# Where the sums over picked rows stand among the query projections, and when the gate exponentials run

### What is the reference?

```python
def chunk(xc):                                  # 128 tokens
    q = (xc @ w_pq).reshape(P_CHUNK, P_HEADS, 2, P_DK // 2)
    s = jnp.einsum('thpd,hpkd->thpk', q, sub_keys)
    s_top, i_top = lax.top_k(s, P_TOPK)
    cand = s_top[..., 0, :, None] + s_top[..., 1, None, :]
    best, ci = lax.top_k(cand.reshape(P_CHUNK, P_HEADS, P_TOPK * P_TOPK), P_TOPK)
    e1 = jnp.take_along_axis(i_top[..., 0, :], ci // P_TOPK, axis=-1)
    e2 = jnp.take_along_axis(i_top[..., 1, :], ci % P_TOPK, axis=-1)
    expert = e1 * N_KEYS + e2
    gate = jax.nn.softmax(best.astype(jnp.float32), axis=-1).astype(xc.dtype)
    act = jax.nn.gelu(jnp.einsum('thkd,td->thk', u_tab[expert], xc), approximate=False)
    return jnp.einsum('thk,thkd->td', gate * act, v_tab[expert])
```

### What was edited?

Sums no longer stand in groups behind a column tile. From half-slot 11 on (counted as 2(2m + j) + half, where a half is 4 of the 8 matmuls of a column half), one or two sums stand behind each half-slot, alternately, which makes 31 sums among the projections where there were 15; the first is behind column tile 2. ScalarE's weighings follow the same plan. The scores of tile m come behind tile m itself, and not in the middle of tile m + 1 (tile 1 stays where it was). The exponential of a unit's gates stands ahead of the weighing of the first dot that follows the unit's best sums in VectorE's program, where it stood ahead of the weighing of the first dot behind the place of the norm.

```diff
-SUMS_AFTER = {4: 3, 5: 4, 6: 4, 7: 4}
+FIRST_SUM = 11
...
-def dots_before(u):
-    at = sum(slots(i) for i in range(1, u + 1))
-    return DOTS_AT[at + NORM_PLACE - 1] if u + 1 < len(UNITS) else DOTS_AT[-1]
+def dots_at_best(u):
+    if u == 0:
+        return 0
+    return DOTS_AT[sum(slots(i) for i in range(1, u)) + 3 * UNITS[u][2]]
+
+
+def sums_after(m, j, half):
+    n = 2 * (2 * m + j) + half - FIRST_SUM
+    return 0 if n < 0 else 1 + n % 2
...
-            def plain(ps, wt, f, src, after, step, frees):
+            def plain(ps, wt, f, src, after, step, frees, between=None):
                 for k in range(K):
+                    if between and k == K // 2:
+                        between()
...
-            summed = 0
+            summed = itertools.count()
+
+            def sums(m, j, half):
+                for _ in range(sums_after(m, j, half)):
+                    add_rows(next(summed))
+
             for m in range(8):
                 ps = tile(TILE[f"pq{m}"])
                 for j in range(2):
                     c = 2 * m + j
+                    if m == 2 and j:
+                        scores(1)
+                    last = plain(ps[:, j * T:(j + 1) * T], use(STREAM["w_pq"] + c // 4), c % 4, hT,
+                                 h_part if c == 0 else None, 1, 1 if c % 4 == 0 else 0, lambda: sums(m, j, 0))
+                    if j:
+                        last.then_inc(tile_ready, 1)
+                    if m == 0 and j:
+                        by_rows(0)
+                        pe.wait_ge(in_keys, 16)
+                        scores(0)
+                    sums(m, j, 1)
                     if m > 1 and j:
-                        scores(m - 1)
-                    last = plain(ps[:, j * T:(j + 1) * T], use(STREAM["w_pq"] + c // 4), c % 4, hT,
-                                 h_part if c == 0 else None, 1, 1 if c % 4 == 0 else 0)
-                last.then_inc(tile_ready, 1)
-                if m == 0:
-                    by_rows(0)
-                    pe.wait_ge(in_keys, 16)
-                    scores(0)
-                if m == 7:
-                    scores(7)
-                for _ in range(SUMS_AFTER.get(m, 0)):
-                    add_rows(summed)
-                    summed += 1
-            for q in range(summed, PICKED - 1):
+                        scores(m)
+            for q in range(next(summed), PICKED - 1):
...
-                    if q == dots_before(u):
+                    if q == dots_at_best(u):
                         gates_exp(u)
...
-            summed = 0
+            summed = itertools.count()
+
+            def weighs(m, j, half):
+                for _ in range(sums_after(m, j, half)):
+                    weigh(next(summed))
+
             for m in range(8):
-                if m > 1:
-                    scores_out(m - 1)
+                for half in range(2):
+                    weighs(m, 0, half)
+                if m == 2:
+                    scores_out(1)
+                weighs(m, 1, 0)
                 ps = take(TILE[f"pq{m}"])
                 fn(flat(qpT[:, 2 * m:2 * m + 2, :]), ps[:, :], ACT.Copy).then_inc(tile_free["act"], 1)
                 if m == 0:
                     scores_out(0)
                 if m == 1:
                     gates_exp(0)
-                if m == 7:
-                    scores_out(7)
-                for _ in range(SUMS_AFTER.get(m, 0)):
-                    weigh(summed)
-                    summed += 1
+                weighs(m, 1, 1)
+                if m > 1:
+                    scores_out(m)
...
-            for q in range(summed, PICKED):
+            for q in range(next(summed), PICKED):
                 weigh(q)
```

### What did one profiled run look like?

One profiled execution on the slowest core, in us unless ns is written; L12 is line 12 of the kernel. 1 busy time (PEld: TensorE's weight loads), 2 busy tenths in 40 slices (PEclk: granted clock), 3 DMA queues, 4 the chain that ended last, 5 costly groups with the idle time before them and its releaser, 6 DMA issues.

```text
span 1577.0 us, 19427 instructions
## 1 busy us (share of the span) xinstructions
PE 1302.9 (83%) x7412; PEld 736.0 (47%) x7412; DVE 867.2 (55%) x2078; ACT 536.3 (34%) x1062; POOL 438.6 (28%) x357
## 2 busy tenths in 40 slices
PE   6999999999876655566666777669999999899997
PEld 4888766697641111111111111117778987455544
DVE  2699675555568888874444444444537533321213
ACT  2344364431233333332322222224575501212112
POOL 0556400171223343333333333320526400000000
PEclk9999999999996777776666566669999999999999
DMA  9557521053769999999999999996232247799994
GB/s 383 205 230 300 204 95 66 18 223 131 303 253 423 421 421 421 421 421 421 421 422 421 421 421 421 421 374 265 74 140 108 108 180 303 298 428 427 427 428 205
DMA packets 53085, 476.00 MB, mean 302 GB/s; under 512 B 6144, under 2 KB 6784, under 8 KB 7552
## 3 DMA queue, kind: packets, MB, share of 16 engines
q0 software_dynamic: 36864, 268.45, 41.2%
q1 hardware_dynamic: 14832, 203.46, 32.2%
q10 hardware_dynamic: 1296, 2.84, 0.5%
HBM read 473.68 MB, written 1.05 MB: 301 GB/s over the span
## 4 chain that ended last, share of the span: by engine, by line
PE 52%; DMA 32%; DVE 8%; ACT 5%; issue 2%; POOL 1%; SPq 0%; DVEq 0%; ACTq 0%
DMA arena<-in_uv,pick 27%; PE psD L633 15%; PE psD L706 6%; PE psD L1130 6%; PE psD L838 4%; PE psY L881 4%; PE psD L711 3%; PE psD L1139 3%; DVE arena L1936 3%; ACT arena L1253 3%; DMA ring<-in_w_in 2%; DMA arena<-in_experts 2%; PE psY L814 2%; ACT L1253 1%; DMA ring<-in_w_mod 1%
## 5 line engine op out<-in xcount | busy, mean ns | idle before, releaser
L881 PE MATMUL psY<-arena 64*64 64x512 f32 x2048 | 406.3, 895 | 220.6 <-ACT arena L1253 213.2
L1669 POOL DMA_INDIRECT arena<-in_uv,pick x256 | 240.0, 937 | 454.7 <-PE psY L881 403.4
L881 PEld LDWEIGHTS psY<-arena 64*64 64x64 f32 x2048 | 74.1, 175 | 548.4 <-ACT arena L1253 512.8
L1936 DVE CUSTOM_DVE_ANT_0 arena<-arena,psD 128x1024 f32<-128x1024 f32 x128 | 156.3, 1221 | 162.7 <-DMA arena<-in_uv,pick 162.7
L1253 ACT ACTIVATE arena<-arena,pick 128x64 f32<-128x64 f32 x256 | 88.7, 346 | 387.0 <-DVE pick L1936 366.3
L1253 ACT ACTIVATE arena<-psD 64x512 f32<-64x512 f32 (+4 forms) x128 | 68.2, 538 | 330.8 <-PE psD L633 109.6
L1936 DVE CUSTOM_DVE_ANT_0 arena<-arena,psY 128x1024 f32<-128x1024 f32 x128 | 153.6, 1214 | 47.2 <-DMA arena<-in_uv,pick 44.7
L1253 ACT ACTIVATE arena<-arena 128x64 f32<-128x64 f32 (+4 forms) x300 | 116.0, 387 | 17.2 <-DVE arena L2293 3.8
L633 PE MATMUL psD<-arena 128*128 128x256 f32 (+4 forms) x352 | 90.7, 399 | 1.4 <-DVE arena L2057 0.7
L1776 DVE SCALAR_TENSOR_TENSOR psY<-arena,pick,psY 128x256 f32<-128x256 f32 x224 | 89.2, 484 | 0.0
L1253 ACT ACT_TABLE_LOAD x58 | 74.4, 1283 | 23.8 <-DVE pick L1936 21.1
(11 more groups left out here) (373 smaller groups left out, 2299.2 us busy)
## 6 DMA issues: line engine op xcount, KB each, us to landing
arena<-in_experts SPq DMA_DIRECT2D x30, 2048.0 KB, 19.5
ring<-in_w_in SPq DMA_DIRECT2D x18, 2048.0 KB, 9.5
ring<-in_experts SPq DMA_DIRECT2D x18, 2048.0 KB, 17.7
ring<-in_w_mod SPq DMA_DIRECT2D x12, 2048.0 KB, 8.8
ring<-in_w_pq SPq DMA_DIRECT2D x4, 2048.0 KB, 8.1
ring<-in_w_out SPq DMA_DIRECT2D x3, 2048.0 KB, 7.9
ring<-in_w_pw SPq DMA_DIRECT2D x2, 2048.0 KB, 8.1
ring<-in_w_o SPq DMA_DIRECT2D x2, 2048.0 KB, 13.0
```

Of the source, the lines that this page charges most:

```text
L881: last = nc.tensor.matmul(y_of[t][at:at + HALF_P, i * 512:(i + 1) * 512], diag[rows, q % DIAGS, :], seats[q % SEATS][rows, D + c * 512:D + ...
L1669: nc.gpsimd.indirect_dma_start(seats[q % SEATS], None, w["uv"], bass.IndirectOffsetOnAxis(index[:, q:q + 1], 0)).then_inc(gathered[q % SEA ...
L1936: nc.vector.tensor_tensor_reduce(u_row, u_row, rows_of[t], 1.0, 0.0, ALU.mult, ALU.add, dots[:, q:q + 1]).then_inc(dot_done, 1)
```

### How fast was the old version?

| | |
|---|---|
| median of 3 runs | 1579.39 us (1578.77 to 1581.85) |
| the profiled execution's own time | 1578.79 us |
| its span in the profile | 1577.0 us |
| PE busy | 1302.9 us (83%) |
| DVE busy | 867.2 us (55%) |
| ACT busy | 536.3 us (34%) |
| POOL busy | 438.6 us (28%) |
| chain that ended last | PE 52%, DMA 32%, DVE 8%, ACT 5% |
| gathers (queue q0) | 36,864 packets, 268.45 MB, 41.2% of the 16 DMA engines' span |

### What did the forecast say?

It took the DMA engines as the bound from 480 us until the gathers end; of 21.4 us of earlier holes 5 to 6 us stay, so 1579.4 - 16 = 1563.4 us; predicted 1563.5 us, range 1557.5 to 1573 us.

### Faster or slower?

Faster: a run takes 1.4% less time than it did.

| | before | after |
|---|---|---|
| median of 4 runs | 1580.62 us (1578.77 to 1582.38) | 1560.32 us (1557.02 to 1562.65) |
| the profiled execution's own time, and its span | 1578.79 us, 1577.0 us | 1562.65 us, 1560.8 us |
| first gather starts | 387.95 us | 393.00 us |
| first projection behind the stage starts | 1070.16 us | 1053.81 us |
| stage between the two | 682.2 us | 660.8 us |

The ratio of after to before is 0.986, with a 95% interval of 0.9844 to 0.9876: 20.3 us by the medians. The two profiled executions differ by 16.2 us only, because the one of after reached the first gather 5.05 us later. So these 5.05 us are put down to the execution and not to the change.

The account below looks back on a forecast made before the run.

Parts of the forecast that it names:

- two waits: Between 400 and 480 us: GpSimd waits 59.4 us for sums that free seats, VectorE 17.3 us at one gate norm.
- a stop of VectorE of 17.3 us at a gate norm: Unit 1's exponential stands behind nine weighings tied to projections; running it ahead of weighing 1 removes the 17.3 us.
- The first sum was to run 13 us earlier: Moved to tile 2, the first sum runs at about 400 us instead of 413 us, 13 us earlier.
- TensorE was to stall 7 us ahead of it: TensorE stalls some 7 us ahead of tile 3, where it is not the bound.
- 21.4 us: DMA engines' idle time between 400 and 480 us, 4.2 + 5.0 + 7.4 + 4.8 us, as the ceiling of the gain.
- 5 to 6 us of that to stay: Of the 21.4 us of DMA holes between 400 and 480 us, 5 to 6 us remain after the change.
- the wait for scores 3: New stall: scores 3 stand behind sum 6 with no dot in reserve, so VectorE stands about 5 us.
- The projections were to end 20 us later: TensorE ends its projections some 20 us later, and nothing behind them is urgent.
- The sums were to come every 2.3 us: One sum per 2.3 us or so of projection and sums, so TensorE about keeps the gathers' pace.
- The other side: Sums, dots and scores wait in a ring, 5 us at each of tiles 3 to 7; about 1583 us, slower chance 0.08.

### Why was the prediction right, and where a step of it missed?

**The cause.** The change shortened the kernel by 20.3 us because it filled the DMA engines in the first 100 us of the gathers. Each of the 256 gathers moves 1.05 MB, and over 460 us of the stage all kernels move 421 GB/s, so the stage is the time of its bytes plus what its start falls short of that pace. This shortfall fell from 26.8 to 5.7 us, and the stage (from the first gather to the first projection behind it) from 682.2 to 660.8 us. In six kernels with shortfalls from 3.3 to 26.8 us, the stage less its shortfall was 655.3 us within 0.6 us. That shows where the time was; what filled the start is shown by kernels with a part of the change.

**Right: what held the gathers.** The prediction named two waits: seats (the buffers of the gathers) that came free late because the sums over the gathered rows started late, and a stop of VectorE of 17.3 us at a gate norm (the gates of one unit divided by their sum), because ScalarE's exponential for it stood behind weighings that are tied to the projections (ten of them, where the prediction counted nine). Both were real. The first sum was to run 13 us earlier, and stands 10.6 us behind the first gather where it stood 25.0 us, which is 14.5 us earlier; TensorE was to stall 7 us ahead of it, and stalled 5.8 us; no wait at the gate norm is left between 388 and 480 us. What each part is worth can be read in steps:

- The exponentials alone at their new places: 1577.01 us, 2.7 less than the kernel before beside it (1579.73 us), and a shortfall of 22.9 us.
- The sums spread over the projections as well, but the first one still behind tile 4: 1567.84 us, another 9.2 less, and a shortfall of 11.4 us.
- The first sum behind tile 2, which is the change: 1560.32 us, another 7.5 less, and a shortfall of 5.7 us. This step also puts 31 sums among the projections in place of 19.

The sums are the main part. With them moved and the exponentials at their old places the kernel took 1566.11 us, 13.6 less than before. The two parts help each other: 13.6 and 2.7 us one by one, but 20.3 us together (19.4 against the runs of the kernel before beside which the parts were measured). At its old place, the exponential of unit 2 lands behind the copy of query tile 6 once the sums have moved. VectorE then stands 7.2 us for it, TensorE 7.0 us for a dot that comes behind it, and one stretch of 20 us moves only 252 GB/s. The second step also moves the scores of each tile behind that tile; no run has that move alone.

**Missed: the size of the holes.** The prediction took 21.4 us as all that could be had between 400 and 480 us, from DMA shares of 0.79, 0.75, 0.63 and 0.76, and expected 5 to 6 us of that to stay, hence 16 us; it was 20.3 us. The term that was sized wrongly is the 21.4 us. The same rows gave 314, 281, 235 and 290 GB/s, which is 107 + 140 + 186 + 131 = 564 GB/s below the full pace, or 26.8 us in stretches of 20 us; and 26.8 - 5.7 = 21.1 us. Of the difference, 0.8 us is that the full pace reads as a share of 1.01 and not 1.00; the rest is that a share overstates what is moved: 0.75 went with 281 GB/s, which is 0.67 of 421. That 5.7 us stayed where 5 to 6 us were expected is in part luck. The prediction counted in shares, and in shares 21.6 us were missing in the first 100 us of the gathers before and 1.2 us after. Bytes are the better measure here: with the shares in their place, the stage less its shortfall scatters over the six kernels from 658.0 to 661.0 us, where bytes leave 654.7 to 655.9 us.

**Sized wrongly: the wait for scores 3.** As a new stall, the prediction had VectorE stand 5 us for scores 3 behind the seventh sum. It stood 8.6 us, and the DMA engines moved 420 GB/s in the stretch around it. The pace fell later, to 372 and 391 GB/s in the next two stretches. With the scores of each tile ahead of the sum behind its last half, VectorE stood 5.2 us, the 16th gather was issued 3.6 us earlier, these stretches moved 421 and 412 GB/s, and the shortfall was 3.3 us. The kernel took 1557.53 us, which the intervals do not tell from the change. So the wait may cost 2 to 3 us, later than where it stands; that is not shown. The projections were to end 20 us later and ended 27 us later (counted from the first gather), with nothing behind them urgent: from the end of the stage to the end of the program it is 506.8 us before and 507.0 us after. The sums were to come every 2.3 us and came every 2.8 us from the seventh to the 31st, which is slower than the gathers' 2.5 us; the stretches of 372 to 393 GB/s lie there, and they are 5.1 of the 5.7 us left.

**The other side did not come.** The way to a slower kernel was a ring of sums, dots and scores that costs 5 us at each of tiles 3 to 7, 25 us in all. VectorE did wait for ScalarE three times between 388 and 480 us, 14.5 us in all, but the whole shortfall that stayed is 5.7 us.

**The full pace and the table load.** Over 460 us of the gather stage each of the six traces moves 421 GB/s. By the Trainium skill, Perfetto Trace Analysis, section "Roofline", a trn2 core that is the only active one is bounded by its 16 DMA engines, at about 435 GB/s in aggregate; the traces agree, 3% below that figure. In the kernel after, the table load for the first moved exponential takes 1.28 us, the exponential 0.21 us and the load back 1.28 us, from 408.23 to 411.03 us without a gap. By the Trainium skill, ScalarE: Activation LUTs, section "What ACT_TABLE_LOAD costs", a load is 1283 ns with a drain of some 1380 ns beside it, 2.66 us in all; the load agrees, and the drain is not to be seen in this place, where a switch there and back takes 2.8 us with the exponential in it.

### What carries over to other kernels?

Where a stage ends in a long stretch at full DMA pace, its length is the bytes plus what its start falls short of that pace: sum that shortfall from GB/s and not from the busy share, and look for what keeps buffers from coming free in it. Here, work that frees a buffer did best spread in small pieces between the work that is not urgent (9.2 us) and started early (7.5 us), and the side tasks of its chain (here an exponential) have to be placed anew with it, since a place that was harmless behind one order can hold several engines in another. A wait on one engine that a queue of buffers covers need not show while it lasts, as the 8.6 us here at 420 GB/s; look at the pace of the stretches behind it before calling it free.

### What did the runs show of the hardware?

- The busy share of the DMA engines hides a loss of pace. In stretches of 20 us with shares of 0.97 to 0.99 the traces show 366 to 411 GB/s, where 1.01 mostly went with 420 to 424; and before the change a share of 0.81 moved 296 GB/s, 0.70 of the full pace.
- Programs with the same code up to a point can reach it some us earlier or later: the first gather starts at 387.95 to 393.00 us in the profiled executions of six kernels that differ only behind it. Stages are better compared from a landmark of their own than from the program's start.
